# Weight chunks of the input projection and the branch outputs loaded one by one, with eight consecutive rows of the input projection in each partition

## The edit

- Of the chunks, only those of `w_o`, `w_down`, `w_ple` and `w_ple_gate` are still fetched in pairs. Those of the input projection and of the three branch outputs are fetched one at a time, 128 columns, in rows of 512 B. A single chunk is issued once the chunk four places before it is multiplied (`gemm_done` at `c - 3`). The order of the chunks stays (`in_turn` is the identity, so `TILES` and `PLACE` are too).
- Partition p now holds rows 8p to 8p+7 of the input projection instead of rows p, p+128, ...; so the transposes of the normalised tokens read every eighth column of `xs`, and the gain is loaded in that form into a tile of its own, `gmix`, by ScalarE's queue.
- `cols1` is transposed after the first pair of chunks instead of before the first matmul, and made by VectorE after the remainders `a_lo`.

```diff
@@ -36,30 +36,37 @@
 BIG = 1e30
 COL_A, COL_AF, COL_M, COL_MI, COL_MF, COL_MO, COL_C, COL_G = 0, 1536, 1544, 3080, 3084, 3088, 3600, 5136
 BA, BM, BO, BC, BG = 0, 12, 24, 28, 40
-GMIX, GFFN, GPLE, GFIN, GMH, WSC = 64, 72, 80, 88, 96, 100
-ROWS1, ROWS2 = 112, 4 * FT
-
-
-JOBS = [("a", j) for j in range(12)]
+GFFN, GPLE, GFIN, GMH, WSC = 64, 72, 80, 88, 92
+ROWS1, ROWS2 = 104, 4 * FT
+
+
+def in_turn(n):
+
+    return list(range(n))
+
+
+TILES = in_turn(KD)
+PLACE = [TILES.index(i) for i in range(KD)]
+JOBS = [("a", j) for j in in_turn(12)]
 for g in range(2):
     JOBS += [(kind, 2 * g + e) for kind in ("cc", "cx", "cb") for e in range(2)]
 JC = 12
 JMC = len(JOBS)
 for g in range(KD // 2):
-    JOBS += [(kind, 2 * g + e) for kind in ("gc", "oc") for e in range(2)]
+    JOBS += [(kind, TILES[2 * g + e]) for kind in ("gc", "oc") for e in range(2)]
 JM = len(JOBS)
-JOBS += [("m", j) for j in range(12)]
+JOBS += [("m", j) for j in in_turn(12)]
 JMA = len(JOBS)
 for g in range(KD // 2):
-    JOBS += [(kind, 2 * g + e) for kind in ("ga", "oa") for e in range(2)]
+    JOBS += [(kind, TILES[2 * g + e]) for kind in ("ga", "oa") for e in range(2)]
 JO = len(JOBS)
-JOBS += [("o", j) for j in range(WT)]
+JOBS += [("o", j) for j in in_turn(WT)]
 JMM = len(JOBS)
-JOBS += [("gm", 0), ("gm", 1)]
+JOBS += [("gm", TILES[0]), ("gm", TILES[1])]
 for g in range(KD // 2):
     if g < KD // 2 - 1:
-        JOBS += [("gm", 2 * g + 2), ("gm", 2 * g + 3)]
-    JOBS += [("om", 2 * g), ("om", 2 * g + 1)]
+        JOBS += [("gm", TILES[2 * g + 2]), ("gm", TILES[2 * g + 3])]
+    JOBS += [("om", TILES[2 * g]), ("om", TILES[2 * g + 1])]
 JWO = len(JOBS)
 JOBS += [("wo", i) for i in range(KD)]
 JF = len(JOBS)
...
@@ -82,7 +89,7 @@
 def paired(c):
 
     c -= c % 2
-    return JOBS[c][0] == JOBS[c + 1][0] and JOBS[c][1] + 1 == JOBS[c + 1][1]
+    return JOBS[c][0] in ("wo", "down", "emb", "pg") and JOBS[c][0] == JOBS[c + 1][0] and JOBS[c][1] + 1 == JOBS[c + 1][1]
 
 
 
...
@@ -379,6 +387,7 @@
             return x.rearrange("p (b t) -> p b t", b=NBATCH)
 
         ident_in, cst_in, rows_in, gates_in = sem("ident_in"), sem("cst_in"), sem("rows_in"), sem("gates_in")
+        gmix_in = sem("gmix_in")
         x_in = [sem(f"x_in{b}") for b in range(TB)]
         past_in, zeroed = sem("past_in"), sem("zeroed")
         w_landed = [sem(f"w_landed{i}") for i in range(4)]
...
@@ -424,7 +433,7 @@
             sem(n) for n in ("fconv_done", "yr_ready", "fsig_done", "hid_ready", "flast_done", "flast_copied", "xple_ready", "yt_ready", "ytr_done"))
         ytr_copied = [sem("ytr_copied0"), sem("ytr_copied1")]
 
-        w_in = d["w_in"][0].rearrange("(k p) n -> p k n", p=P)
+        w_in = d["w_in"][0].rearrange("(p k) n -> p k n", p=P)
 
         def rows_of(mat):
             return mat.rearrange("(k p) n -> p k n", p=P)
...
@@ -470,7 +479,8 @@
 
             def load(c):
                 if not paired(c):
-                    sp.wait_ge(gemm_done, c - 3)
+                    if c >= 4:
+                        sp.wait_ge(gemm_done, c - 3)
                     sp.dma_start(of_chunk(raw, c), weights(c, P)).then_inc(w_landed[c % 4], 16)
                 if c >= 4:
                     sp.wait_ge(gemm_done, c - 2)
...
@@ -616,7 +626,7 @@
             brows = d["b_in"][0]
             for r0, c0, n in ((BA, COL_A, 12), (BM, COL_M, 12), (BO, COL_MO, 4), (BC, COL_C, 12), (BG, COL_G, 24)):
                 pool.dma_start(rows1[r0:r0 + n, :], brows[c0:c0 + n * P].rearrange("(t p) -> t p", p=P)).then_inc(rows_in, 16)
-            for r0, name in ((GMIX, "g_mix"), (GFFN, "g_ffn"), (GPLE, "g_ple"), (GMH, "g_mhead")):
+            for r0, name in ((GFFN, "g_ffn"), (GPLE, "g_ple"), (GMH, "g_mhead")):
                 n = KD if r0 != GMH else WT
                 pool.dma_start(rows1[r0:r0 + n, :], d[name][0].rearrange("(t p) -> t p", p=P)).then_inc(rows_in, 16)
             pool.dma_start(rows1[GFIN:GFIN + KD, :], d["g_final"].rearrange("(t p) -> t p", p=P)).then_inc(rows_in, 16)
...
@@ -720,6 +730,7 @@
         @block.scalar
         def _(act):
             act.dma_start(cst[:, 0:P], d["cst"][:, 0:P]).then_inc(ident_in, 16)
+            act.dma_start(gmix[:], d["g_mix"][0].rearrange("(p k) -> p k", p=P)).then_inc(gmix_in, 16)
             act.wait_ge(consts_ready, 4)
             for b in range(TB):
 
...
@@ -768,17 +779,17 @@
                 elif kind == "o":
                     biased(c, sig_o[:, i, :], BO + i, ACT.Tanh, 0.5)
                 elif kind == "gc":
-                    if i >= 2:
-                        evicted(act, AT_JOB[("oc", i - 2)])
-                    biased(c, gateC[:, i % 2, :], BG + 2 * KD + i, ACT.Tanh, 0.5)
+                    if PLACE[i] >= 2:
+                        evicted(act, AT_JOB[("oc", TILES[PLACE[i] - 2])])
+                    biased(c, gateC[:, PLACE[i] % 2, :], BG + 2 * KD + i, ACT.Tanh, 0.5)
                 elif kind == "ga":
-                    if i >= 2:
-                        evicted(act, AT_JOB[("oa", i - 2)])
-                    biased(c, gateA[:, i % 2, :], BG + i, ACT.Tanh, 0.5)
+                    if PLACE[i] >= 2:
+                        evicted(act, AT_JOB[("oa", TILES[PLACE[i] - 2])])
+                    biased(c, gateA[:, PLACE[i] % 2, :], BG + i, ACT.Tanh, 0.5)
                 elif kind == "gm":
-                    if i >= 4:
-                        evicted(act, AT_JOB[("om", i - 4)])
-                    biased(c, gateM[:, i % 4, :], BG + KD + i, ACT.Tanh, 0.5)
+                    if PLACE[i] >= 4:
+                        evicted(act, AT_JOB[("om", TILES[PLACE[i] - 4])])
+                    biased(c, gateM[:, PLACE[i] % 4, :], BG + KD + i, ACT.Tanh, 0.5)
                 elif kind == "wo":
                     gained(c, 1, i, GFFN)
                 elif kind == "down" and i // KD == len(PARTS) - 1:
...
@@ -953,10 +964,10 @@
 
             hi(0)
             hi(1)
-            act.wait_ge(cols_ready, 1)
+            act.wait_ge(gmix_in, 16)
             for k in range(KD):
                 s = 4 + 2 * (k % 2)
-                gain = cols1[:, GMIX + k:GMIX + k + 1]
+                gain = gmix[:, k:k + 1]
                 act.wait_ge(xt_done, k + 1)
                 act.activation(a_hi[:, k, 0:TP], psum[:, s, :], ACT.Copy, scale=gain)
                 act.activation(a_hi[:, k, TP:T], psum[:, s + 1, 0:TS], ACT.Copy, scale=gain).then_inc(ahi_ready, 1)
...
@@ -987,6 +998,8 @@
                     act.activation(s_f[:], y_f[:], ACT.Tanh, scale=0.5).then_inc(fsig_done, 1)
                 else:
                     hi(c + 2)
+                    if c == 0:
+                        act.wait_ge(cols_ready, 1)
                     out_of(c)
                 if steps:
                     step(steps[-1])
...
@@ -1019,8 +1032,6 @@
         def _(pe):
 
             pe.wait_ge(ident_in, 16)
-            pe.wait_ge(rows_in, 16 * 11)
-            pe.transpose(psum[:, 0, 0:ROWS1], rows1[0:ROWS1, :], ident[0:ROWS1, 0:ROWS1]).then_inc(cols_done, 1)
             pe.wait_ge(xn_ready, TB)
 
             def token_columns(k):
...
@@ -1028,12 +1039,11 @@
                 if k >= 2:
                     pe.wait_ge(a_ready, k - 1)
                 for b in range(QB):
-                    pe.transpose(psum[:, s, b * P:(b + 1) * P], xs[:, b, k * P:(k + 1) * P], ident)
-                pe.transpose(psum[:, s + 1, 0:TS], xs[0:TS, QB, k * P:(k + 1) * P], ident[0:TS, 0:TS]).then_inc(xt_done, 1)
+                    pe.transpose(psum[:, s, b * P:(b + 1) * P], xs[:, b, k:D:KD], ident)
+                pe.transpose(psum[:, s + 1, 0:TS], xs[0:TS, QB, k:D:KD], ident[0:TS, 0:TS]).then_inc(xt_done, 1)
 
             token_columns(0)
             token_columns(1)
-            pe.wait_ge(cols_ready, 1)
             pe.wait_ge(consts_ready, 4)
 
             def mean_square(number):
...
@@ -1081,25 +1091,25 @@
                 if a:
                     last.then_inc(gemm_done, 1)
 
-            def pair_by_tile(c, arrived, each, then=None):
+            def pair_by_tile(c, arrived, each, then=None, order=tuple(range(KD))):
 
                 xhi, xlo = operands(c)
                 for e in range(2):
                     pe.wait_ge(lo_ready, c + e + 1)
                     if c:
                         evicted(pe, c + e - 2)
-                for k in range(KD):
-                    pe.wait_ge(arrived, each(k))
+                for n, k in enumerate(order):
+                    pe.wait_ge(arrived, each(n))
                     for e in range(2):
                         for a in range(2):
                             dst, cols = acc((c + e) % 2)[:, a, :], slice(a * HALF, (a + 1) * HALF)
-                            pe.matmul(dst, w_hi[:, (c + e) % 2, k, :], xhi[:, k, cols], start=(k == 0), stop=False)
+                            pe.matmul(dst, w_hi[:, (c + e) % 2, k, :], xhi[:, k, cols], start=(n == 0), stop=False)
                             pe.matmul(dst, w_hi[:, (c + e) % 2, k, :], xlo[:, k, cols], start=False, stop=False)
```

(36 more changed lines are left out.)

## The computation

```python
def _rmsnorm(x, g):
    xf = x.astype(jnp.float32)
    y = xf * lax.rsqrt(jnp.mean(xf * xf, axis=-1, keepdims=True) + EPS)
    return (y * g.astype(jnp.float32)).astype(x.dtype)
...
def _layer(x, pe, prm, past):
...
    h = _rmsnorm(x, g_mix)
    z = h @ w_in + b_in
    (aq, ak, av, af, mq, mk, mv, mi, mf, mo, cb, cc, cx, ga, gm, gc) = _split_cols(z)
...
    ym = jax.nn.sigmoid(mo) * hm
    uc, conv1 = _causal_dwconv(cc * cx, conv0, w_sconv)
    yc = (cb * uc) @ w_oc
    merged = (jax.nn.sigmoid(ga) * (ya @ w_oa) + jax.nn.sigmoid(gm) * (ym @ w_om)
              + jax.nn.sigmoid(gc) * yc)
    x = x + merged @ w_o
    h2 = _rmsnorm(x, g_ffn)
    ua, ub = jnp.split(h2 @ w_up, 2, axis=-1)
    uac, ffn1 = _causal_dwconv(ua, ffn0, w_fconv)
    x = x + (jax.nn.silu(uac + b_fconv) * ub) @ w_down
    gate = jax.nn.sigmoid(_rmsnorm(x, g_ple) @ w_ple_gate)
    x = x + gate * (pe @ w_ple)
...
```

## Baseline

| | |
|---|---|
| time, median of 3 | 1436.98 us (1435.38 to 1437.98) |
| the profiled execution: time, span | 1444.95 us, 1443.2 us |
| TensorE matmul busy (PE) | 1332.8 us, 92% |
| VectorE, ScalarE, GpSimd busy | 590.9, 411.8, 539.8 us |
| chain that ended last: PE; DMA; DVE | 75%; 11%; 7% |
| in it: DMA raw<-in_w_in | 9% |
| issue of 1 MB of w_in (32 of them), median to landing | 9.9 us |
| issue of 512 KB of w_up in rows of 512 B (44), median | 3.8 us |
| issue of 1 MB of w_down (8), median | 5.1 us |

### Its profile

The page is one execution under the profiler, slowest core; times in us unless marked ns, Lnnn a source line. Parts: engine busy times, 40 slices in busy tenths (PEclk is TensorE's granted clock), DMA queues, the critical chain, the costliest instruction groups (busy, mean ns, idle before and its releaser), DMA issues.

```text
span 1443.2 us, 21580 instructions
## 1 busy us (share of the span) xinstructions
PE 1332.8 (92%) x9073; PEld 1211.7 (84%) x9073; DVE 590.9 (41%) x916; ACT 411.8 (29%) x660; POOL 539.8 (37%) x316
## 2 busy tenths in 40 slices
PE   3999999988899999799995989999999999999896
PEld 3998777767678778787895989899999999999796
DVE  3100446320100203157364145587724773273366
ACT  4233433322223232322431223322211211113422
POOL 5332445424122222222341326455544554355530
PEclk9998999998999997799998899999999999999999
DMA  5444622234655632313434323222133222213212
GB/s 159 55 74 54 125 59 45 45 44 103 133 130 154 141 72 44 45 44 56 114 89 77 78 74 111 63 85 87 60 103 88 75 88 73 89 52 95 74 59 72
DMA packets 134903, 118.47 MB, mean 82 GB/s; under 512 B 9492, under 2 KB 123492, under 8 KB 134644
## 3 DMA queue, kind: packets, MB, share of 16 engines
q1 hardware_dynamic: 133846, 115.80, 34.4%
q0 software_dynamic: 816, 1.22, 0.3%
q10 hardware_dynamic: 144, 0.07, 0.0%
HBM read 109.72 MB, written 7.35 MB: 81 GB/s over the span
## 4 chain that ended last, share of the span: by engine, by line
PE 75%; DMA 11%; DVE 7%; ACT 3%; POOL 2%; issue 2%; SPq 1%; DVEq 0%; ACTq 0%; POOLq 0%
PE psum L1075 20%; PE psum L1076 19%; PE psum L1080 19%; DMA raw<-in_w_in 9%; PE psum L1096 1%; PE psum L1148 1%; PE psum L1166 1%; POOL w_lo L607 1%; PE psum L1098 1%; PE psum L1097 1%; PE psum L1191 1%; DVE sq L1489 1%; PE psum L1240 1%; ACT w_hi L751 1%; PE psum L1200 1%
## 5 line engine op out<-in xcount | busy, mean ns | idle before, releaser
L607 POOL TENSOR_TENSOR w_lo<-raw,w_hi 128x1024 fp32r<-128x1024 f32 (+3 forms) x180 | 400.0, 2226 | 757.8 <-ACT w_hi L751 756.4
L1075 PE MATMUL psum<-a_hi,w_hi 128*128 128x288 f32 x1760 | 500.9, 309 | 17.8 <-ACT w_hi L751 13.0
L1076 PE MATMUL psum<-a_lo,w_hi 128*128 128x288 f32 x1760 | 486.9, 301 | 0.0
L1075 PEld LDWEIGHTS psum<-a_hi,w_hi 128*128 128x128 f32 x1760 | 342.2, 194 | 44.9 <-issue 25.7
L1076 PEld LDWEIGHTS psum<-a_lo,w_hi 128*128 128x128 f32 x1760 | 342.6, 195 | 2.1 <-issue 1.8
L751 ACT ACTIVATE w_hi<-raw 128x1024 fp32r<-128x1024 f32 (+3 forms) x180 | 172.7, 961 | 595.8 <-PE psum L1080 394.0
L1080 PE MATMUL psum<-a_hi,w_lo 128*128 128x288 f32 x1760 | 270.7, 296 | 0.1
L1080 PEld LDWEIGHTS psum<-a_hi,w_lo 128*128 128x128 f32 x1760 | 247.8, 189 | 0.3 <-POOL w_lo L607 0.3
L1075 PE MATMUL psum<-hid_hi,w_hi 128*128 128x288 f32 x352 | 95.6, 298 | 2.1 <-ACT w_hi L751 2.1
L1076 PE MATMUL psum<-hid_lo,w_hi 128*128 128x288 f32 x352 | 95.4, 296 | 0.0
L1779 DVE TENSOR_TENSOR xT<-psum,xT 128x576 f32<-128x576 f32 x32 | 24.2, 757 | 127.4 <-PE psum L1080 114.5
(11 more groups left out here) (415 smaller groups left out, 1874.2 us busy)
## 6 DMA issues: line engine op xcount, KB each, us to landing
raw<-in_w_in SPq DMA_DIRECT2D x32, 1024.0 KB, 9.9
raw<-in_w_up SPq DMA_DIRECT2D x44, 512.0 KB, 3.8
kp<-in_cache_k SPq DMA_DIRECT2D x32, 256.0 KB, 5.4
vp<-in_cache_v SPq DMA_DIRECT2D x32, 256.0 KB, 4.3
raw<-in_w_down SPq DMA_DIRECT2D x8, 1024.0 KB, 5.1
xs<-in_x_prompt SPq DMA_DIRECT2D x8, 512.0 KB, 10.0
raw<-in_w_o SPq DMA_DIRECT2D x4, 1024.0 KB, 5.3
raw<-in_w_ple_gate SPq DMA_DIRECT2D x4, 1024.0 KB, 5.0
```

Of the source, the lines that this page charges most:

```text
L607: pool.tensor_tensor(of_chunk(w_lo, c), of_chunk(raw, c), w_hi[:, c % 2, 0:kt, :].bitcast(F32), ALU.subtract).then_inc(lo_ready, 1)
L1075: pe.matmul(dst, w_hi[:, slot, k, :], xhi[:, at_tile[k], cols], start=(k == 0), stop=False)
L1076: pe.matmul(dst, w_hi[:, slot, k, :], xlo[:, at_tile[k], cols], start=False, stop=False)
```

## On the chip

The edit saved 3.1% of the run time.

The change took the kernel from a median of 1437.48 us (1435.38 to 1438.84) to 1392.38 us (1391.44 to 1392.78). The ratio is 0.9687, with a 95% interval of 0.967 to 0.9703: 45 us, twice what was forecast. The profiled execution of the kernel before took 1444.95 us, 7.5 more than its median, and that of the kernel after 1392.56, so the spans differ by 52.4 us (1443.2 and 1390.8) and every stage difference read from the two traces is somewhat too large for the timed runs.

What follows compares the result with a forecast made beforehand. The prediction took TensorE to bound the kernel, 1332.8 us busy in a span of 1443.2. It summed 4 + 15 + 6 - 4 = 21 us off 1437, so 1416 us, with a range from 1397 to 1440.

Steps and rivals of the forecast that it cites:

- the gate loads behind short output chunks: Branch-output stages: a 1 MB gate pair issues only after the previous gate matmuls; two short output chunks cover 14.38 and 15.20 us.
- the earlier issue: Branch-output stages: with single chunks, the first is issued one gate chunk, about 6 us, earlier.
- half the bytes: Branch-output stages: a single gate chunk has half the bytes of a pair; counted together with the earlier issue.
- 15 us from TensorE's idle time between 270 and 500 us: Between 270 and 500 us: TensorE idles 22 us, of which single chunks were to give back 15.
- 6 us from that between 700 and 860 us: Between 700 and 860 us: TensorE idles another 22 us, of which 6 were to be gained.
- the mLSTM chain's own: Between 700 and 860 us: much of TensorE's 22 us idle was put down to the mLSTM chain itself.
- the busy time was held for fixed: Whole kernel: an earlier load can give back only TensorE's idle time, with 1332.8 us busy in 1443.2.
- Four microseconds: Kernel start: taking the bias table off the path moves the first matmul from 26.17 to near 22, 4 us gained.
- the weights of both chunks to land at 18.2 us: Kernel start: weights land at about 18.2; splitting two chunks remains, 2.00 us on ScalarE and partly beside it 4.64 on GpSimd.
- The rival: Input projection: packets cost by number, DMA share 0.47 doubles, ten chunks lose 2 us each, about 1457 us; slower 0.13.
- the 4 us set against the gain: Whole sum: some 4 us lost to strided transposes and to smaller packets.

## Looking back

### Why the prediction was right in direction and too small

**The main cause.** In three stages two gate chunks (512 KB each, from the input projection) and two short output chunks alternate. Fetched as a pair, the next two gate chunks could be issued only when both gate chunks before them were multiplied, so that two short output chunks had to cover a transfer of 8 to 16 us. Fetched one by one, the even gate chunk is issued one gate chunk earlier. This lead makes the gain. With single loads alone, and nothing else of the change, the kernel took 1395.25 us (ratio 0.9688 to the kernel before, the whole change 0.9687). With the whole change, but two single loads issued together at the pair's time, it took 1429.73 us (ratio 0.9917): the lost lead costs some 33 us. With single loads in only these three stages it took 1395.29 us (0.9681).

**Right: the mechanism and the place.** The prediction named the gate loads behind short output chunks and the earlier issue. It also counted on half the bytes; that gave some 4 us at most, not told from nothing. The three gate stages became 24.4, 20.8 and 9.1 us shorter in the traces, all else nearly even.

**The step that failed: a whole stage stood in the sum at nothing.** The sum took 15 us from TensorE's idle time between 270 and 500 us, the convolution's gate stage and what follows it, and 6 us from that between 700 and 860 us, the mLSTM's gate stage. The attention's gate stage, 520 to 677 us, lies between the two and had no term and no reason for having none. It became 20.8 us shorter. The chain of the kernel before had three loads of w_in issued in it (14.42, 9.00 and 9.06 us). The other two terms were too small as well, but nearer: 22.3 us by the end of the mLSTM columns for the 15, and 9.1 for the 6.

**Also wrong: much of the later idle time was called the mLSTM chain's own.** Of 18 us idle in the mLSTM's gate stage 10 went with the change and 8 stayed, so that this was half right. How such a reading goes wrong is seen in the attention's gate stage. A wait of TensorE of 8.44 us was listed there as one for the mLSTM's copy `k_s`. But that copy stood on ScalarE behind the split of a weight chunk that waited 11.98 us for its transfer; with the load issued earlier TensorE has no wait at all in that stage.

**Wrong in size: the busy time was held for fixed.** The sum took gain from idle time alone. TensorE's busy time fell too, by 10.5 us in all for the same number of matmuls. After the gap of 8.44 us the granted clock was 0.62 for the next 6.3 us, a mixture of the 1.2 and 2.4 GHz levels, which costs some 2.4 us by an estimate from these two numbers, and two score matmuls took 2.08 us where they take 1.02 without the gap. The Trainium skill, page "TensorE: Matmul & The Clock Gate", section "HAM oscillation — how this bites in real kernels", describes this: waits for DMA between groups of matmuls let each group start at the lower clock. The trace agrees, with 0.62 after the gap and 1.00 at the same place without it. How much of the timed gain is clock stays open: no run kept the gaps and held the clock. An estimate on the high side comes from the medians of the timed runs, where the granted clock was 0.957 in the kernel before and 0.9695 with single loads alone. If TensorE had always been busy, the lower clock would have cost 62 of 1442.25 us and 43 of 1395.25, so some 19 of the 47 us between them.

**The start.** Four microseconds were forecast from taking the bias table off the path, with the first matmul near 22; it came 2.5 us earlier (26.17 to 23.70). The sum took the weights of both chunks to land at 18.2 us, as a pair. Loaded singly the second chunk was split only at 19.96, and the first matmul waited for GpSimd's remainder of it. With the pairs put back and the table off the path the first matmul was at 21.33, so that the forecast held for pairs; with single loads and the table left on the path it was at 23.94, so that here the table was worth only 0.2 us. Why that single load of 512 KB takes 15.8 us (4.12 to 19.94), although 2 MB of weights are asked for at the start either way, was not tried.

**The rival and the 4 us set against the gain.** The prediction feared that packets of the input projection cost by number and not by bytes, so that the DMA share doubles and the kernel takes about 1457 us. The traces bear out a part: between 26 and 120 us the share rose from 0.47 to 0.66, not to 0.94, and 512 KB in rows of 512 B take a median of 8.5 us to land where 1 MB in rows of 1 KB, with the same row order, takes 9.0. In the first stage this did no harm, because a single chunk is issued up to three chunks' matmuls ahead (6.4 us each), so that 8.5 us are covered, and TensorE was busy for all of the 64.5 us from 44 to 108.5. Over the first 24 chunks there is a price: single loads reached the first gate chunk at 236.61 us, pairs with the start and row order of the change at 229.84 (pairs everywhere) and 229.06 (pairs outside the gate stages). About 2.4 us of it are the start and most of the rest a lower granted clock between 105 and 200 us (0.91, with pairs 0.95 and 0.96); whether the single loads bring on that clock is not shown. The Trainium skill, page "DMA: Bandwidth & Descriptors", section "Measured (HBM→SBUF, 128 partitions, SWDGE, issued from GpSimd)", advises to batch transfers to 1 MiB and more. By the bytes moved per us of landing the trace agrees; for the kernel's time it does not, since here the larger transfer had to be issued later. What decides is landing time against lead. The strided transposes cost little: over 32 of them the median of the matmul records is 276 ns where it was 273, and that of the weight loads 190 where it was 143.

### What to carry to other kernels

When two tiles share one transfer, the transfer can start only when both places are free; where long and short tiles alternate, that can put the whole transfer behind the short ones. Compare for each load the work between its issue and its use with its landing time, and split a load where the work is the smaller, even if the small packets cost DMA time that is idle anyway. Where pairs land in time, splitting them gains nothing. When TensorE waits for another engine, follow that engine's own last wait before putting the gap down to it, and count beside the gap the matmuls after it that run at the lower clock. Add up a forecast stage by stage over the whole span, so that none is left out.

### What the runs showed of the hardware

- The same 512 KB in rows of 512 B take 8.5 us to land from the input projection and 3.7 us from the up-projection; rows of the first lie 32,832 B apart, of the second 22,528 B, and the loads of the first overlap each other and others. Which of these makes the difference was not tried. Halving the transfer of the first shortened its landing by only 0.5 us (9.0 to 8.5), with the same row order; two halves issued together took a median of 10.1.
- With eight consecutive rows in a partition the median landing of the single chunks was 8.5 us, with rows 128 apart 9.2, and of the pairs 9.0 and 9.9, each from one execution; with single loads the kernel's time does not show it (ratios 0.9687 and 0.9688).
- After a gap of 8.44 us in TensorE's work the granted clock was 0.50 until 613 us, 4.3 us into the matmuls that followed, and 1.00 from 615.
